# The entries of the seven-product stages rearranged, and the order of VectorE's work in each pair of tiles

**Trace summary.** How to read it: one execution, slowest core, us unless ns; L and a number is a source line. 1 busy time by engine, 2 the same in 40 slices (tenths; PEclk the granted TensorE clock), 3 DMA queues, 4 the chain that set the end, 5 groups by cost and what they waited for, 6 DMA issues and landing times. The chain is left out here.

```text
span 3785.1 us, 56192 instructions
## 1 busy us (share of the span) xinstructions
PE 3541.8 (94%) x21520; PEld 2950.8 (78%) x21520; DVE 1818.7 (48%) x2859; ACT 1497.3 (40%) x2459; POOL 1398.3 (37%) x756
## 2 busy tenths in 40 slices
PE   5999999999998999999989998999998997879998
PEld 5899776688997899766688996888886874648886
DVE  7566745585668556745585565111115104561112
ACT  4354434553545344435553443212123234234223
POOL 2454433334543444433334442222222430024443
PEclk8999999999998999999999999999998998889999
DMA  3343343223432343433223432222212321013331
GB/s 105 100 113 85 98 127 112 85 67 100 114 85 70 99 122 86 105 115 107 85 78 100 112 100 67 61 61 61 61 56 57 88 82 52 1 45 90 99 95 61
DMA packets 569034, 322.45 MB, mean 85 GB/s; under 512 B 30266, under 2 KB 563360, under 8 KB 568480
## 3 DMA queue, kind: packets, MB, share of 16 engines
q1 hardware_dynamic: 568864, 320.22, 29.7%
HBM read 318.08 MB, written 2.10 MB: 85 GB/s over the span
## 5 line engine op out<-in xcount | busy, mean ns | idle before, releaser
L898 POOL TENSOR_TENSOR w_lo<-w_raw,w_hi 128x1024 fp32r<-128x1024 f32 x244 | 595.0, 2441 | 1306.8 <-ACT w_hi L974 1306.8
L974 ACT ACTIVATE w_hi<-w_raw 128x1024 fp32r<-128x1024 f32 x244 | 258.1, 1059 | 879.1 <-PE psum L2497 771.8
L2497 PE MATMUL psum<-h_hi,w_hi 128*128 128x512 f32 x1248 | 505.7, 405 | 31.3 <-DVE h_ctx_lo L1782 22.3
L2497 PE MATMUL psum<-h_lo,w_hi 128*128 128x512 f32 x1248 | 494.8, 397 | 0.0
L2497 PE MATMUL psum<-h_hi,w_lo 128*128 128x512 f32 x1248 | 493.2, 395 | 0.0
L2548 PE MATMUL psum<-t_hi,set_hi 128*128 128x256 f32 x1408 | 405.6, 288 | 51.0 <-ACT silu L1024 29.4
L933 POOL TENSOR_TENSOR set_lo<-w_raw,set_hi 128x1024 fp32r<-128x1024 f32 x88 | 215.2, 2445 | 543.3 <-DVE set_lo L1727 468.1
L2548 PE MATMUL psum<-t_lo,set_hi 128*128 128x256 f32 x1408 | 402.1, 286 | 0.0
L2548 PE MATMUL psum<-t_hi,set_lo 128*128 128x256 f32 x1408 | 402.0, 286 | 0.0
L2548 PE MATMUL psum<-b_hi,set_hi 128*128 128x256 f32 x1056 | 304.2, 288 | 23.2 <-DVE b_lo L1674 14.9
L2497 PEld LDWEIGHTS psum<-h_hi,w_hi 128*128 128x128 f32 x1248 | 236.5, 190 | 106.4 <-issue 35.1
(11 more groups left out here) (524 smaller groups left out, 7819.7 us busy)
## 6 DMA issues: line engine op xcount, KB each, us to landing
w_raw<-ffn_w SPq DMA_DIRECT2D x120, 512.0 KB, 3.8
w_raw<-ffn_w_gate SPq DMA_DIRECT2D x88, 512.0 KB, 4.2
w_raw<-ffn_w_up SPq DMA_DIRECT2D x88, 512.0 KB, 4.1
ada_raw<-ada_w SPq DMA_DIRECT2D x72, 512.0 KB, 4.8
w_raw<-ffn_w_down SPq DMA_DIRECT2D x64, 512.0 KB, 4.2
w_raw<-w_in SPq DMA_DIRECT2D x60, 512.0 KB, 3.8
w_raw<-ffn_w_down SPq DMA_DIRECT2D x32, 384.0 KB, 3.6
w_raw<-w_out SPq DMA_DIRECT2D x24, 512.0 KB, 3.7
```

The source lines that it names most:

```text
L898: nc.gpsimd.tensor_tensor(w_lo[:, i, :], w_raw[:, i, :], w_hi[:, i, :].bitcast(F32), ALU.subtract).then_inc(lo_ready, 1)
L974: nc.scalar.activation(w_hi[:, pos, :], w_raw[:, pos, :], ACT.Copy).then_inc(hi_ready, 1)
L2497: last = nc.tensor.matmul(dst, w[:, pos, k * P:(k + 1) * P], rhs[g][r](k0 + k), start=k == 0 and m == 0, stop=k == nk - 1 and m == 2)
```

**Starting point.**

- median of three runs: 3779.15 us
- the profiled execution, its own time: 3787.16 us
- its span in the profile: 3785.1 us
- mean granted TensorE clock, share of full speed: 0.967
- TensorE matmul busy: 3541.8 us (94%)
- VectorE busy: 1818.7 us (48%)
- ScalarE busy: 1497.3 us (40%)
- GpSimd busy: 1398.3 us (37%)
- matmuls of the seven-product units (L2548): 7392, four stages with 88 units

**Reference program.**

```python
def rms_norm(x, g):
    return x * lax.rsqrt(jnp.mean(x * x, axis=-1, keepdims=True) + EPS) * g

def swiglu(h, wg, wu, wd):          # wg, wu: 1024 x 2816, wd: 2816 x 1024
    return (jax.nn.silu(h @ wg) * (h @ wu)) @ wd

def first_block(x, ...):
    for l in range(2):
        x = x + 0.5 * swiglu(rms_norm(x, ffn_norm_g[l, 0]), ffn_w_gate[l, 0], ffn_w_up[l, 0], ffn_w_down[l, 0])
        x = x + token_mixer(rms_norm(x, mix_norm_g[l]), ...)
        x = x + 0.5 * swiglu(rms_norm(x, ffn_norm_g[l, 1]), ffn_w_gate[l, 1], ffn_w_up[l, 1], ffn_w_down[l, 1])
    return rms_norm(x, final_norm_g)
```

**Patch.** The first two weight slots and then the gain vectors are loaded ahead of the other constants, and the gains are turned after three of the eight chunks of `x`. At an entry the order is new: the second sum of the `t` tiles for the last four chunks (product 5, `t4`) is made after all other operands and not within each chunk; the copy of the first product stands ahead of the entry's last chunk on ScalarE; the last three squares, their additions and the norm's statistics are moved into the first pair, and the norm's matmuls into its second unit; the weight sums of the coming gate unit are made a chunk or more earlier in the down projection. GpSimd's second low part no longer waits for VectorE's last one. In each pair VectorE now adds the two partial products back to back as soon as product 4 is done, and makes the low part of the weight sums after that; product 5 waits for one of these additions and not for two. In the first pair of a part, too, the sums are now made through a copy of the tile in PSUM.

The diff, cut to its core:

```diff
+            gate_and_up(0, 0, ffn_gate[0], ffn_up[0], True, range(2))
...
-                    sp.dma_start(dst[row:row + n, :], src.rearrange("(r p) -> r p", p=P)).then_inc(consts_loaded, 16)
+                    sp.dma_start(dst[row:row + n, :], src.rearrange("(r p) -> r p", p=P)).then_inc(gains_loaded, 16)
                     row += n
+            gate_and_up(0, 0, ffn_gate[0], ffn_up[0], True, range(2, SLOTS))
+            sp.dma_start(ones[:], a["c_ones"]).then_inc(consts_loaded, 16)
...
                 pool.wait_ge(*set_hi_ready(*g(3, 3)))
+                nc.gpsimd.tensor_tensor(lo[:, 2 * SLOT:3 * SLOT], w_raw[:, 2 * r + 1, :], hi[:, 2 * SLOT:3 * SLOT].bitcast(F32),
+                                        ALU.subtract).then_inc(set_lo_ready.sem, 1)
 
                 pool.wait_ge(*last_lo_ready(*g(1, 1)))
-                nc.gpsimd.tensor_tensor(lo[:, 2 * SLOT:3 * SLOT], w_raw[:, 2 * r + 1, :], hi[:, 2 * SLOT:3 * SLOT].bitcast(F32),
-                                        ALU.subtract).then_inc(lo_ready, 2)
+                nc.gpsimd.memset(credits[:, 18:19], 0.0).then_inc(lo_ready, 2)
...
+                            part_copy(gate, 0, silu, 0)
+                            entry()
+                            act.wait_ge(*x_updated(layer, y - 1))
+                            copy_second(turn, 1)
+                            part_copy(gate, 0, silu, 1)
+                            set_high(turn, up, 1, steps=(0,))
+                            part_copy(gate, 0, silu, 2)
+                            b_last_high(layer, j)
+                            set_high(turn, up, 1, steps=(2,))
+                            square(layer, v, y, DEFER, [(x_lat, 0, T)])
+                            set_high(turn, up, 1, steps=(1,), sums=sums)
+                            for c in range(DEFER + 1, KD):
+                                square(layer, v, y, c, [(x_lat, 0, T)])
+                        else:
+                            set_high(turn, up, 1, steps=(0,))
+                            if q == pairs[0]:
+                                act.wait_ge(*x_updated(layer, y + part * KD - 1))
+                                copy_second(turn, 1)
+                            part_copy(gate, 0, silu, 0)
+                            set_high(turn, up, 1, steps=(2,))
+                            part_copy(gate, 0, silu, 1)
+                            part_copy(gate, 0, silu, 2)
+                            set_high(turn, up, 1, steps=(1,), sums=sums)
+                            if q > pairs[0]:
+                                a_high(q - 1)
...
+            def b_last_sums(gain):
+
+                for i in range(HALF_K):
+                    t = t_keep[:, i, :]
+                    nc.vector.scalar_tensor_tensor(t, x_lat[:, HALF_K + i, 0:HALF_T], gain(HALF_K + i), t, ALU.mult, ALU.subtract).then_inc(b_sum.sem, 1)
+
+            def b_last_low(layer, j):
+
+                for i in range(HALF_K):
+                    dve.wait_ge(*b_hi_ready(layer, j * B_BLOCKS + 5 * HALF_K + i + 1))
+                    nc.vector.tensor_tensor(t4_lo[:, i, :], t_keep[:, i, :], t4_hi[:, i, :].bitcast(F32), ALU.subtract).then_inc(b_lo_ready.sem, 1)
...
-                    dve.wait_ge(*product_done(*g(6, 4)))
-                    dve.wait_ge(*parted(*g(3, 1)))
-                    nc.vector.tensor_tensor(out_11, whole, out_11, ALU.add).then_inc(combined.sem, 1)
-                    between(0)
                     dve.wait_ge(*product_done(*g(6, 5)))
                     dve.wait_ge(*parted(*g(3, 2)))
-                    nc.vector.tensor_tensor(out_22, chain, out_22, ALU.add).then_inc(combined.sem, 1)
-                    between(1)
+                    nc.vector.tensor_tensor(out[:, 1, HALF_T:T], chain, out[:, 1, HALF_T:T], ALU.add).then_inc(combined.sem, 1)
+                    dve.wait_ge(*parted(*g(3, 1)))
+                    nc.vector.tensor_tensor(out[:, 0, 0:HALF_T], whole, out[:, 0, 0:HALF_T], ALU.add).then_inc(combined.sem, 1)
+
+                def joined_last(g, r, out):
...
+                        if q == 0:
+                            entry()
+                            set_sums_of(turn, up, 1, (layer, copies))
+                            joined(gate, 0, silu)
+                            for c in range(DEFER - 2, DEFER):
+                                norm_add(layer, v, c, T)
+                            sums_low(up, 1, True)
+                            set_last_sum(up, 1, True)
+                            for c in range(DEFER, KD):
+                                norm_add(layer, v, c, T)
+                            joined_last(gate, 0, silu)
+                            set_last_low(turn, up, 1)
                             copies += 1
-                        set_sums_of(turn, up, 1, (layer, j * COPIED + copies) if later else None)
-
-                        def during_gate(at):
-                            if at == 0:
-                                sums_low(up, 1, later)
-                            if at == 1:
-                                set_last_sum(up, 1, later)
-                                if q == 0:
-                                    inverse_root(layer, v, [(0, T)], 7)
-                                if later:
-                                    a_low(q - 1)
-                            if at == 2:
-                                set_last_low(turn, up, 1)
-
-                        joined(turn, gate, 0, silu, (root, root), during_gate, (scaled.sem, 1))
-                        last = q == pairs[-1]
-                        if not last:
-                            copies += 1
-                            set_sums_of(turn + 1, next_gate, 0, (layer, j * COPIED + copies))
-
-                        def during_up(at):
-                            if at == 0 and not last:
+                            set_sums_of(turn + 1, next_gate, 0, (layer, copies))
+                            joined(up, 1, gated_1)
+                            sums_low(next_gate, 0, True)
+                            set_last_sum(next_gate, 0, True)
+                            inverse_root(layer, v, [(0, T)], 2)
+                            scale(gate, silu, roots)
+                            scale_last(turn, 0, silu, roots, (scaled.sem, 1))
+                            set_last_low(turn + 1, next_gate, 0)
+                            joined_last(up, 1, gated_1)
+                            rooted_silu(q, silu)
+                            scale(up, gated_1, factor)
+                        else:
+                            set_sums_of(turn, up, 1, (layer, copies))
+                            joined(gate, 0, silu)
+                            sums_low(up, 1, True)
+                            set_last_sum(up, 1, True)
+                            if q > pairs[0]:
+                                a_low(q - 1)
+                            joined_last(gate, 0, silu)
+                            scale(gate, silu, roots)
+                            set_last_low(turn, up, 1)
+                            scale_last(turn, 0, silu, roots, (scaled.sem, 1))
+                            if not last:
+                                copies += 1
+                                set_sums_of(turn + 1, next_gate, 0, (layer, copies))
+
+                            joined(up, 1, gated_1)
+                            if not last:
                                 sums_low(next_gate, 0, True)
-                            if at == 1:
-                                if not last:
-                                    set_last_sum(next_gate, 0, True)
-                                dve.wait_ge(*silu_done(layer, f + 2 * q + 2))
-                                nc.vector.tensor_tensor(silu[:], silu[:], rstd[:, 0:T].rearrange("p (o n) -> p o n", o=1).broadcast_to([P, 2, T]),
-                                                        ALU.mult).then_inc(rooted.sem, 1)
-                                dve.wait_ge(*rooted(layer, j * (NF // 2) + q + 1))
-                            if at == 2 and not last:
+                                set_last_sum(next_gate, 0, True)
+                            rooted_silu(q, silu)
+                            joined_last(up, 1, gated_1)
+                            scale(up, gated_1, factor)
+                            if not last:
                                 set_last_low(turn + 1, next_gate, 0)
-
-                        joined(turn, up, 1, gated_1, (silu[:, 0, :], silu[:, 1, :]), during_up, (gated_ready.sem, 2))
+                        scale_last(turn, 1, gated_1, factor, (gated_ready.sem, 2))
...
-                        if c >= KD - 3:
+                        if HALF_K <= c < KD - 1:
                             if part == len(PARTS) - 1:
-                                following(c - KD + 3)
+                                following(c - HALF_K)
                             else:
-                                set_step(c - KD + 3, turn + 1, next_gate)
```

(99 more changed lines are left out.)

190 lines of the change are left out of this document (91 added, 99 removed).

**Effect.** Run time went up by 1.2%.

The kernel after took 3825.59 us, the median of four runs (3824.88 to 3833.69), against 3778.72 us before (four runs, 3777.75 to 3790.0). The ratio is 1.0124, with a 95% interval of 1.0104 to 1.0144: slower by 47 us, where 35 us less were forecast.

The account below looks back on a forecast made before the run. It took TensorE as the limit inside stages, and VectorE with ScalarE's serving order at the entries. Savings of 12 (start), 11 (layer 1) and 12 us (behind the mixers) made 35, so 3744 us, range 3722 to 3770.

Parts of the forecast that it names:

- Inside a stage TensorE is the limit: Within seven-product stages TensorE is busy throughout at full clock, VectorE 7.83 us in 10; no change expected in the other pairs.
- Slower if VectorE comes late in all 88 units: Other side: VectorE's joining work behind product 4 comes 0.6 us late per unit, costing 53 us, ending at 3797; chance 0.06.
- At the start 12 us: Kernel start: most of the 10.6 us wait and part of the 12.9 us one saved, together 12 us.
- at the entry of layer 1 11 us: Layer 1's entry: the 8.3 us wait and part of the next saved, with less low-clock time, 11 us.
- behind the mixers 6 us each: Two entries behind the mixers: half of their 13.5 us saved, 6 us each with some clock.
- the allowance for what comes back in the first pair: First pair: moved work returns where VectorE has about 2 us spare in 10, so about half of what is lost counted.
- The norm's root is no longer needed as early: At the entries: the first unit no longer needs the norm's root as early; no separate size given.

**Why the prediction was wrong.**

The forecast was 3744 us, 35 us faster; the kernel took 3825.59 us, 47 us slower (ratio 1.0124, interval 1.0104 to 1.0144). The main cause of the measured outcome is a pair of dependences that the new order lengthened, one in the middle of the stages and one in each stage's first pair. With VectorE's low part of the weight sums put back ahead of the additions, the kernel took 3800.55 us; with the norm's root made earlier in the first pair instead, 3807.89 us; with both, 3775.33 us, which is 50 us less than the change and 0.9981 of before. Even then it is 31 us over the forecast; the first three units of the four stages still take 26 us more than before.

- *Inside a stage TensorE is the limit and VectorE, at 7.83 us in 10, has room, so that the other pairs don't change.* This is the step that failed first. The forecast asked whether the one addition falls within the product that follows it, and whether VectorE's sum of work fits, and in the middle units both are so. It did not follow the loop: product 4, VectorE's additions, everything that stands behind them on VectorE up to the next unit's weight sum, ScalarE's high part of that sum and the two copies behind it, product 4 of the next unit. Moving the low part (1.2 us) and one addition from ahead of product 4's end to behind it made this loop 10.63 to 10.76 us long where the unit's matmuls take 10.08. 44 units pay 0.55 or 0.67 us, 28 us in all. Swapping two calls in the pairs brought all of them back to 10.08 us and the kernel down by 25 us. Put alone into the kernel before, the same order cost 46 us, of which about 30 us are such units, and 16 us are longer waits at the start of the down projections.
- *Slower if VectorE comes late in all 88 units, by 0.6 us each, for 53 us.* This way to the other side was named and given a chance of 0.06. The amount per unit was right (0.55 or 0.67 us). Half of the units pay it: the first four units of a stage, the first two of its second and third part and the last one before each down projection don't.
- *At the start 12 us, at the entry of layer 1 11 us, behind the mixers 6 us each.* Up to the end of the first unit, 26 us of these 35 came. At the start the first product runs at 24.83 us and not at 33.44, but the first unit then takes 33.5 us and not 30.9, so 6 us are left of 12. At layer 1 the 8.3 us of idle time became 1.2, while the wait behind it only went from 7.8 to 7.3 us: 8 of 11. Behind the mixers the first unit took 17.3 and 18.5 us, not 23.9, which is the 12 us forecast, though not by its working: the waits for the low part are 13.5 us for both entries together, and half of that is 3.4 us each and not 6; nearly all of them went. In every stage a new wait of 3.1 to 3.8 us for VectorE's addition stands ahead of the first unit's last product, where before it was at most 1.2; no run tested it alone. The step that failed is the allowance for what comes back in the first pair. It was put at half of the waits, with no chain behind it. The second and third units of the four stages together took 61 us more than before, which is more than twice those 26 us.
- *The norm's root is no longer needed as early.* True for the first unit, not for the third. The root scales the gate tile, whose last quarter is in the bank that the third unit writes. With the statistics in the second unit, the third began 2.5 us late and then waited 3.70 us ahead of its product 4, and took 17.3 to 18.5 us, not 10.08. Part of that is the clock: in the third stage the granted clock was 1.00 up to that product 4 and 0.71 from there to the unit's end (1238.47 to 1244.36 us). With the root made earlier the first three units of the four stages took 214.0 us in sum and not 235.9 (18 us less by the medians). With both edits and without the additions of squares that were moved into the first pair, the kernel took 3764.11 us, another 11 us less (14 in the traces): the backlog on VectorE, which the forecast did have in mind, is that size.
- *What was not seen at all:* the second and third part of each stage begin with a unit of 9.95 us where it took 11.90. The change makes the weight sums there sooner and through PSUM; which of the two did it was not tested. That is 16 us to the good, and hides more than half of the 28 us in any average over a stage.

By the share of busy time nothing was lost: VectorE had 1790.2 us of work and before 1818.7. The Trainium skill, in "Perfetto Trace Analysis", section "Optimization Strategies", says, for a matmul engine that waits for others, to "optimize those engines that are blocking the critical path to keep the matmul engine going". The traces agree that VectorE blocked it; what blocked was a position in its queue and not its load, as two swapped calls of equal cost were worth 25 us.

**What to carry to other kernels.**

Before an operation is moved behind a wait in an engine's queue, follow the loop from that wait through every engine back to itself and add up its durations; compare that sum with the period of the limiting engine, and not the engine's busy share with 1. Deferred work is free only up to its first reader, so name that reader in the next two or three tiles (here a PSUM bank that a scaled tile still occupies). And where a change has effects of both signs in one stage, compare the traces matmul by matmul: the average over the stage showed 10 us where +28 and -16 lay under it.

**What the runs showed of the hardware.**

VectorE and GpSimd hold each other up where both read two operands from SBUF. At the third stage's entry of the kernel after, GpSimd's second low part no longer waits for VectorE and lands beside VectorE's sums:

```profile
1182.11 2.38 POOL L936 TENSOR_TENSOR set_lo<-w_raw,set_hi 128x1024 fp32r<-128x1024 f32 x1 [3.26 <-ACT set_hi L1026]
...
1183.01 2.56 DVE L1762 TENSOR_TENSOR set_lo<-set_sums,set_hi 128x1024 fp32r<-128x1024 f32 x1 [1.64 <-ACT set_hi L1029]
1184.44 3.38 POOL L938 TENSOR_TENSOR set_lo<-w_raw,set_hi 128x1024 fp32r<-128x1024 f32 x1
1185.49 2.88 DVE L1770 TENSOR_TENSOR w_raw<-w_raw,set_sums 128x512 f32<-128x512 f32 x1
```

VectorE's two operations take 2.56 and 2.88 us. The same two, on the same tiles, take 1.23 and 0.68 us at the second stage's entry, where GpSimd runs nothing beside them (at 806.67 and 807.82 us), and 1.21 and 0.68 us with one operand in PSUM (at 1263.19 and 1209.51 us). At the third stage's entry they end 1.08 us after GpSimd's first operation (1184.49) and 0.55 us after its second (1187.82), as if nearly all of each ran only once GpSimd was done. GpSimd's second operation, which begins while VectorE's first still runs, takes 3.38 us and not 2.38. The Trainium skill, in "SBUF — State Buffer", section "Summary: rules for kernel authors", states that when VectorE has two SBUF inputs while GpSimd's operation reads SBUF, the second to issue "fully blocks" until the first finishes; the trace agrees. The multiplication by the root, both operands in SBUF, likewise took 3.21 us beside GpSimd's operations with only the new order of additions in the kernel before, and 1.21 us clear of them in the kernel after. The collision may be a reason why that entry kept a first unit of 24.0 us when the ones behind the mixers fell to 17.3 and 18.5; it was not tested alone, and before had one of its kind there too (2.86 us at 1181.65).

A stretch that no edit touches has two speeds. From its 15,000th to its 17,800th matmul, in the second block, the program took 494.7 us in the profiled executions of before, of the kernel with the root earlier and of the one with the new order alone, and 485.5 us in those of after and of the other three, at a granted clock of 1.00 where it was looked at (2400 to 2500 us of before and after). So the span of one profiled execution can carry 9 us that come from no edit in this stretch. Each kernel was profiled once, so whether its speed changes from run to run or goes with the kernel isn't shown, and what made it wasn't found.
